# Four adaLN weight units moved into the prefix loop, a readout spread over one product, and a later wait for the merged pair

**Profiler page.** The page is one execution under the profiler, slowest core; times in us unless marked ns, Lnnn a source line. Parts: engine busy times, 40 slices in busy tenths (PEclk is TensorE's granted clock), DMA queues, the critical chain, the costliest instruction groups (busy, mean ns, idle before and its releaser), DMA issues.

```text
span 436.7 us, 7325 instructions; the slowest of 8 cores (431.3 to 436.7 us)
## 1 busy us (share of the span) xinstructions
PE 410.9 (94%) x2988; PEld 371.3 (85%) x2988; DVE 195.2 (45%) x452; ACT 143.0 (33%) x316; POOL 7.8 (2%) x15
## 2 busy tenths in 40 slices
PE   0699999999999999999999999979999999999993
PEld 0377787866868899999999888949999999999993
DVE  3345476999558535764412423472332232310002
ACT  2245466666244436214532401362110110111111
POOL 1000000000000010000210000000000000000000
PEclk9999999999999999999999999999999999999998
DMA  7998999732853046655655699999998777777201
GB/s 190 322 303 238 322 335 337 254 124 77 281 146 146 1 152 228 210 184 194 225 171 183 193 264 322 335 317 313 334 317 275 275 269 252 232 255 260 87 2 56
DMA packets 15874, 98.00 MB, mean 224 GB/s; under 512 B 2016, under 2 KB 2400, under 8 KB 5600
## 3 DMA queue, kind: packets, MB, share of 16 engines
q1 hardware_dynamic: 15840, 97.53, 68.7%
HBM read 96.34 MB, written 1.18 MB: 223 GB/s over the span
## 4 chain that ended last, share of the span: by engine, by line
PE 86%; DVE 6%; DMA 3%; ACT 2%; issue 1%; SPq 0%; DVEq 0%
PE p_products L1429 52%; PE p_products L1357 11%; PE p_products L1287 4%; DMA sb_raw_weights<-w_ada 3%; PE p_products L1398 2%; PE p L1266 2%; PE p L1240 2%; PE p_products L1345 2%; PE p L1345 1%; PE p L1382 1%; PE p L1545 1%; PE p L1276 1%; PE p L1253 1%; PE p L1577 1%; DVE sb_squares L751 1%
## 5 line engine op out<-in xcount | busy, mean ns | idle before, releaser
L1429 PE MATMUL p_products<-sb_middle,sb_raw_weights 128*128 128x148 f32 x1216 | 157.4, 289 | 0.0
L1429 PEld LDWEIGHTS p_products<-sb_middle,sb_raw_weights 128*128 128x128 f32 x1216 | 154.6, 189 | 0.4
L1357 PE MATMUL p_products<-sb_weight_halves,sb_h_prefix_halves 128*128 128x512 f32 x288 | 69.0, 396 | 0.0
L1357 PEld LDWEIGHTS p_products<-sb_weight_halves,sb_h_prefix_halves 128*128 128x128 f32 x288 | 53.5, 188 | 14.3 <-issue 3.5
L1429 PE MATMUL p_products<-sb_hidden,sb_raw_weights 128*128 128x148 f32 x352 | 44.5, 289 | 0.0
L1429 PEld LDWEIGHTS p_products<-sb_hidden,sb_raw_weights 128*128 128x128 f32 x352 | 44.4, 190 | 0.0
L1195 DVE TENSOR_SCALAR sb_gate_with_history<-sb_gate_with_history,sb_constants 128x8 f32<-128x8 f32 x11 | 2.5, 231 | 45.0 <-ACT sb_gate_with_history L694 45.0
L694 ACT ACTIVATE sb_gate_with_history<-p_products 128x296 f32<-128x296 f32 x11 | 4.6, 417 | 54.6 <-PE p_products L1429 47.7
L1287 PE MATMUL p_products<-sb_middle,sb_raw_weights 128*128 128x149 f32 x128 | 20.1, 316 | 0.0
L1287 PEld LDWEIGHTS p_products<-sb_middle,sb_raw_weights 128*128 128x128 f32 x128 | 18.6, 208 | 0.1
L1429 PEld LDWEIGHTS p_products<-sb_merged,sb_raw_weights 128*128 128x128 f32 x128 | 16.2, 190 | 1.0 <-DVE sb_merged L1184 1.0
(11 more groups left out here) (268 smaller groups left out, 492.2 us busy)
## 6 DMA issues: line engine op xcount, KB each, us to landing
sb_raw_weights<-w_main SPq DMA_DIRECT2D x48, 1024.0 KB, 7.0
sb_raw_weights<-w_ada SPq DMA_DIRECT2D x24, 1024.0 KB, 14.5
sb_raw_weights<-w_down SPq DMA_DIRECT2D x8, 1024.0 KB, 5.3
sb_raw_weights<-w_main SPq DMA_DIRECT2D x8, 512.0 KB, 14.3
sb_x_prefix<-x_prefix SPq DMA_DIRECT2D x7, 512.0 KB, 14.3
sb_raw_weights<-w_down SPq DMA_DIRECT2D x4, 768.0 KB, 4.4
sb_x_own<-x_own SPq DMA_DIRECT2D x1, 592.0 KB, 6.3
y<-sb_y_out SPq DMA_DIRECT2D x2, 296.0 KB, 2.2
```

The lines of the kernel that those rows point to most:

```text
L1357: last = pe.matmul(zi(j) if part else zf(j), hp[:, j % 2, a, k, :], halves[:, k // 2, b, at:at + HW], start=(q == 0 and k == 0), stop=(q = ...
L1429: last = pe.matmul(pz[:, bank, i * T:(i + 1) * T], unit(m)[:, at:at + P], moving[:, k0 + k, :], start=start, stop=stop, skip_group_check=n ...
```

**Old kernel.**

- runs of the kernel: 438.08, 480.81, 439.25 us; median 439.25
- the profiled execution, its own time: 438.46 us
- its span on the slowest core (core 3): 436.7 us
- spans of cores 0 to 7: 435.3, 433.2, 434.5, 436.7, 435.9, 435.1, 431.3, 435.2 us
- TensorE matmul busy: 410.9 us, 94%
- weight loads of TensorE busy: 371.3 us, 85%
- VectorE, ScalarE, GpSimd busy: 195.2, 143.0, 7.8 us
- moved by DMA: 98.00 MB, mean 224 GB/s

**Computes.**

```
cs = silu(c)
ada = cs @ w_ada + b_ada                                  # 1024 x 6144
sh1, sc1, gt1, sh2, sc2, gt2 = split(ada, 6)
h = rmsnorm(x, g_pre_mix) * (1 + sc1) + sh1
q, f, i, g, bg, cg, xv = split(h @ w_in)
o = recurrence(silu(q), f, i, state)                      # blockwise, causal
y_a = (rmsnorm(o, a_norm) * silu(g)) @ w_pa
y_b = (bg * conv3(cg * xv)) @ w_pb
ga, gb = split(sigmoid(h @ w_bgate))
x = x + gt1 * rmsnorm((ga * y_a + gb * y_b) @ w_o, g_post_mix)
h = rmsnorm(x, g_pre_ffn) * (1 + sc2) + sh2
gate, val = split(h @ w_up)
x = x + gt2 * rmsnorm((silu(conv3(gate)) * val) @ w_down, g_post_ffn)
```

**Modification.** Units 16 to 19 move into the prefix loop, two behind tile 5 and two behind tile 6, and their loads move to right behind unit 15, ahead of the weights of product 4. VectorE copies their rows behind its last work of the prefix loop; the columns become an action of product 6, in bank p4 instead of p7; the addition follows `own_logf` on VectorE, and the matmuls of the diagonal (behind product 10) wait for it, because they reuse p4. The readout of the sample and halo tokens goes into product 19: one head's three matmuls ahead of K-tile 2 and one ahead of K-tile 6 in each block. Product 30 waits for the third merged pair at its start, and for the fourth ahead of K-tile 6 of its first block.

```diff
-ADA_LATE = {N_PB: (16,), N_PB + 2: (17,), N_PA: (18,), N_PA + 3: (19,), N_UP - 1: (20, 21, 22, 23)}
+ADA_SHIFT2 = {PRE - 2: (16, 17), PRE - 1: (18, 19)}
+ADA_LATE = {N_UP - 1: (20, 21, 22, 23)}
...
-    [("ada", a) for a in range(KD, 2 * KD)]
+    [("ada", a) for a in range(KD, 2 * KD + KD // 2)]
...
+SH_READOUT_IN = 19
...
-                    src = p7[:, 0:4 * 4].rearrange("p (i h c) -> p i h c", h=2, c=2)
+                    bank = p4 if section == ADA_SECTIONS[4] else p7
+                    src = bank[:, 0:4 * 4].rearrange("p (i h c) -> p i h c", h=2, c=2)
...
                 kd_of(PRE - 1)
-
+                keep_ada_rows(2)
...
-                steps[5] += [own_logf]
+                steps[5] += [own_logf, shift2_ready]
...
-                steps[N_PA + 3] += [lambda: keep_ada_rows(2)]
...
-                        if n == N_O + 1:
-                            shift2_ready()
...
-                        if r == 0:
+                        if r == 1:
                             pe.wait_ge(sem("o_rstd"), 1)
...
                     if r == 2:
+                        pe.wait_ge(sem("ms_read"), PRE + 1)
+                    else:
                         pe.wait_ge(sem("readout"), 1)
-                    else:
-                        pe.wait_ge(sem("ada_read"), 2)
+                    bank = p4 if r == 2 else p7
...
+                            if n == N_O and (i, k) == (0, 6):
+                                pe.wait_ge(sem("merged"), 4)
+                            if n == SH_READOUT_IN and k in (2, 6):
+                                readout_sh(2 * i + k // 4)
...
+                    for a in ADA_SHIFT2.get(j, ()):
+                        ada_of_section(a)
...
-                    pe.wait_ge(sem("ms_read"), PRE + 1)
-                    pe.wait_ge(sem("ada_read"), 1)
+                    pe.wait_ge(sem("ada_read"), 2)
...
-                steps[18] += [readout_sh]
...
-                for n in (N_PB, N_PB + 2, N_PA, N_PA + 3):
-                    steps[n] += [lambda a=a: ada_of_section(a) for a in ADA_LATE[n]]
-                steps[N_O] += [lambda: section_columns(2)]
+                steps[6] += [lambda: section_columns(2)]
...
-                before = {N_PB: ("bank3", 3), N_PA: ("readout", 1), N_O: ("merged", 4)}
+                before = {N_PB: ("bank3", 3), N_PA: ("readout", 1), N_O: ("merged", 3)}
```

More of the change, by code:

```diff
@@ L1304, in section_columns @@
                     if r == 2:
+                        pe.wait_ge(sem("ms_read"), PRE + 1)
+                    else:
                         pe.wait_ge(sem("readout"), 1)
-                    else:
-                        pe.wait_ge(sem("ada_read"), 2)
+                    bank = p4 if r == 2 else p7
                     for i in range(4):
-                        last = pe.matmul(p7[:, 4 * i:4 * i + 4], ada_rows[:, i * P:(i + 1) * P], pair_rows, start=True, stop=True)
+                        last = pe.matmul(bank[:, 4 * i:4 * i + 4], ada_rows[:, i * P:(i + 1) * P], pair_rows, start=True, stop=True)
                     last.then_inc(sem("ada_T"), 1)
@@ L1578, in states, with readout_sh @@
                         last.then_inc(sem("state_mm"), 1)
[L1580 to L1589, removed]
+                def readout_sh(hd):
+                    if hd == 0:
+                        pe.wait_ge(sem("decayed"), 2)
+                        pe.wait_ge(sem("S0_in"), 16)
+                    at = hd * SH
+                    pe.matmul(p5[:, at:at + SH], head(vt_sh, hd), A_sh[:, hd, :], start=True, stop=True)
+                    pe.matmul(p5[:, at:at + LS], head(S0, hd), Qb[:, hd, SAMP], start=False, stop=False, skip_group_check=True)
+                    last = pe.matmul(p5[:, at + LS:at + SH], head(S_halo, hd), Qb[:, hd, HALO_T], start=False, stop=False,
+                                     skip_group_check=True)
+                    if hd == H - 1:
+                        last.then_inc(sem("o_sh"), 1)
                 def readout_own():
```

**Outcome.** Faster: a run takes 1.1% less time than it did.

The changed kernel takes 434.78 us (median of 5, 434.35 to 434.95) against 439.25 (median of 5, 438.08 to 480.81): ratio 0.9893, 95% interval 0.9871 to 0.9916, less than the 2% that a measurement of this kernel separates from no change. Its profiled execution took 434.68 us with a span of 432.9 us on core 2.

A forecast was written before the change was run, and what follows sets the result against it. TensorE was taken as the bound, the up products' start as held by a weight load. Slowest core 5: 435.1 - 0.8 - 1.4 = 432.9, with 1.76 around it 434.7 us; own range 433.2 to 436.0, whole range 432.6 to 438.0.

The forecast's parts named there:

- The bound: Start of the first up products: bound by the second up unit's weight load, with ScalarE next; start at 290.1, not 292.53.
- Bookkeeping: TensorE's moved units and columns: 4.96 us into the prefix loop, 5.8 out behind product 22, -0.8 us.
- the 1.05 of the rival: Product 30's wait for the fourth merged pair stays uncovered: 1.05 us back, 435.8 us; chance 0.02.
- The readout: Readout's narrow matmuls spread among product 19's wide ones: 0 us taken, the product with the readout near 6.7 us.
- the +1.0 on its other side: Spread readout: four resumptions of wide products instead of one, at up to 0.25 us each, would cost +1.0.
- the 0.7 us estimated from that: Spread readout: if weight loads alone set the pace, 6.0 us in place of 6.73, the sum 0.7 us better.
- The landing: Second up unit, issued at 278.3, lands by 285 (6.7 us), 4 us ahead of the first chunk; -2.4 us on core 3.
- the account in bytes: Loads issued from 250.3 to 261.2 us: six 1 MB units need 19 us at 323 GB/s, delaying the up units.
- Both falls: TensorE's falls to 1.2 GHz, behind the up products' wait and behind the narrow readout, go: 1.7 us each.
- the rival of falls behind the new places: TensorE falls to 1.2 GHz behind both moved pairs and the columns, 1.7 us each: 439.8 us; chance 0.03.
- The sum by core: Predicted spans: core 3 431.8, core 0 431.3, core 5 slowest at 432.9 us; 1.76 around it gives 434.7.

The follow-up runs named there:

- extra loads: Changed kernel with four unused loads where units 16 to 19 stood in the load order: 1 MB each 467.96 us, 0.5 MB each 466.65 us, 128 KB each ratio 1.0085.
- the loads of 128 KB: Changed kernel with four unused loads of 128 KB each where units 16 to 19 stood in the load order: ratio 1.0085.
- the two halves: Changed kernel with the readout as one block again behind product 18: 435.64 us; kernel before with only the readout spread over product 19: 438.53 us.
- the two repeats: Changed kernel unaltered, timed twice more: 433.91 us, ratio 0.9901, and 433.88 us, ratio 0.9911, to the kernel before.

**Why the prediction was right, and where it was off.**

The time, 434.7 predicted and 434.78 measured, is closer than its parts, and partly so by luck, as the last paragraph shows.

**The bound.** A weight landing, not ScalarE, set the start of the up products: right. With extra loads the start follows the landing by 0.2 us through landings from 290.7 to 295.6; without late units it follows ScalarE by 0.15.

**Bookkeeping.** -0.8 predicted, -0.74 measured (161.58 to 160.84). The pairs cost 1.85 + 5.71 - 5.48 and 1.85 + 4.24 - 4.04 us, 4.13 where 4.06 was predicted; the columns 0.79 instead of 0.9. The merge is covered by K-tile 6; uncovered it would have cost 1.33, more than the 1.05 of the rival, as TensorE's resumption behind the wait was left out of the price.

**The readout.** 0 was taken (the +1.0 on its other side counts four resumptions and leaves out the 0.11 of the one that they replace). From the start of product 19 at 233.34 (229.30 and 32 records of 0.1262) to its end at 240.06 are 6.72 us, against 2.58 + 4.15 = 6.73 before. The Trainium skill (TensorE: Matmul & The Clock Gate, Part 3, The mechanism) has weight loads pulled ahead of running matmuls; the 0.7 us estimated from that is not there, and the measurement decides: the narrow records hid behind the wide ones no better than in one block.

**The landing.** This step missed. 6.7 us after its issue, by 285, with 4 us to spare was predicted, from the longest landing of a calm stretch; measured were 8.8 on core 2, 7.4 to 10.3 over the cores, and a margin of 0.75 us (core 1: landing 289.28, chunk 290.03) to 3.6. The stretch isn't calm: 264 to 284 us is 0.72 to 0.84 full. On core 2 the eight loads issued from 240 to 271 us did land in 5.2 to 5.8 us, as predicted; behind them, from 275.7 to 276.7, SyncE issues three writes of states, 0.5 MB in all, which the prediction does not list. Nothing else but the weight units is issued there, but no run takes the writes away, so it is not shown that they make the landing longer. And the account in bytes, six MB that need 19 us, counts the smaller part, as the loads of 128 KB show. The conclusion stood because ScalarE was late enough, not because the size was right.

**The clock.** Both falls go on all 8 cores, at 1.67 us each where 1.7 was predicted. That the idling brings one and the narrow block the other is borne out by the two halves. Why a block of the same instructions brings a fall on three cores of eight, or on one, stays open. In the rival of falls behind the new places, the 436.3 for two falls is a span; as a time it is 438.1, still below 439.25, so three falls are still what it takes to be slower.

**The sum by core.** Adding A to C, core 3 lost 4.70 us (4.9 predicted), core 0 3.74 (4.0), core 5 2.05 (2.2). Core 5 was to be the slowest at 432.9. It came out at 431.9, and core 2 has the 432.9: the last microsecond lies in when a core's tile work starts, which the prediction took as fixed. That the latest start was 122.5 us before and 122.4 after, on different cores, is luck; in the two repeats it was 121.9 and 122.0, and the times were 433.91 and 433.88.

**What to carry to other kernels.**

Where an instruction waits for several semaphores, compare its start with the landings before believing the named releaser. A small load late in a ring of few slots costs its place far more than its bytes: move it to where the DMA engines rest. Filler work belongs where the engine waits for another, and on several cores two rare losses must both go before the time moves.

**What the runs showed of the hardware that was not expected.**

Twenty-four narrow records in one block were followed on some cores by a stretch at a granted clock of 0.79 that cost 1.67 us; the same records a head at a time among wide ones took the same time (6.72 us) and were followed by none on any core of the changed kernel. And 0.5 MB of extra loads put the landing of one unit from 7.4 to 10.3 us over the cores to 12.7 to 15.6, with 0.3 of the DMA engines in use some 30 us earlier (core 4).
